# One load of the query, key and value weights for the first two token groups, and products stored as whole slabs

## The chip, the cores and the metric

One Trainium2 chip, the same program on its 8 cores. Each core takes 2 of the 16 sequences and shares nothing with the others. The metric is the device time of the slowest core in microseconds.

## What is computed

One layer of a decoder trunk. Cut to what matters (T = 2048 tokens, D = 1024, 256 memory tokens a sequence):

```python
h = rms_norm(x, norm_mix)
qa, ka, va, qg, kg, vg, glr, rg = split(h @ w_in)            # 3088 columns
o_a = moba_attention(qa, ka, va, rp_table)                   # 8 heads of 64, block-sparse, causal
log_a = log_sigmoid(glr @ w_gate_up + b_gate) / 16
o_g = rms_norm(gla_chunked(qg, kg, vg, log_a)) * silu(rg)    # 4 heads, gated linear attention
x = x + concat(o_a, o_g) @ w_out
h, m = rms_norm(x, norm_xattn), rms_norm(mem, norm_mem)
qx = h @ w_xq
kx, vx = split(m @ w_xkv)
x = x + softmax(qx @ kx.T / 16) @ vx @ w_xo                  # 4 heads of 256, per head
h = rms_norm(x, norm_mlp)
x = x + square(relu(h @ w_up)) @ w_down                      # 4096 hidden
return rms_norm(x, norm_final)
```

## The kernel before

A core's 4096 tokens are cut into 8 groups of 512 (four per sequence), a group into four tiles of 128 tokens. A Python planner (`arrange`) writes out one list of jobs. Every engine walks this same list in order and executes its part of each job, with semaphore waits between engines; so the list is the order of work on TensorE (PE), ScalarE (ACT), VectorE (DVE) and the SP queue.

Weights come as slabs of 128 x 8 x 512 (1 MB in bf16). POOL (GpSimd) issues their loads in the order of `P.slabs` (`pool_program`, L1362 on; the load is L1389): each waits for the last matmul that used its slot, and for the slot's store if there was one. There are three slots in `wsl`; from group 1 on the buffer `kmT` is a fourth (`P.ring`). The first loads of a slab read float32 from the input and cast on the way. Once per slab SP stores the bf16 copy to `wcopy` in DRAM (L1359), and later uses reload this copy. For w_in that store is at the first use (L128: `at = 0`), for other weights at the first or second, by row. SP waits for the slab to land, then issues the store (L1358).

The turn of group i of the outer loop is: queries, keys and values of group i (`project_qkv`: `qp`, `kp` at L762, `vp` at L766; slabs of w_in at columns 0, 512 and 1024); the output projection of group i-1 (`op`, L898, two slabs of w_out, the attention half and the linear half of `mixT` as input); the rest of group i's projections (`project_rest`: `lr` L772, `gp`, `vg`, `rp`; three more slabs of w_in); cross attention of group i-1 (L908 to L926), its MLP (`up` L934, `dn` L942), and between these, in places handed out by `Filler.slot`, the steps of group i's block attention (`qk` L800, `pv` L811) and linear attention (L826 to L864). `norm1` jobs normalise a tile on ACT and DVE (L967, L1133), `norm2` jobs transpose it on PE (L756) and scale it on DVE into `hAC` (L1136).

The opening differs. Group 0 is projected from `hAC[HA]`. In place of an output projection and the MLP it has the memory stage (`memory_products`): the keys and values of both sequences' memory tokens (`kx`, `vx`, L870) from four slabs of w_xkv, and then two sets of products that replace weights for all later groups: `wk` (L879), w_xq times the keys, and `vw` (L889), the values times w_xo, eight slabs in all, which SP stores to `wcopy` (L1332, L1333, L1337). They are evacuated by ACT and DVE in turn (L1055, L1255; L1064, L1264). Their buffers are two halves of the later part of `VA` (`keep_AB`) and `kmT`. As each half is used three or four times, the evacuation of `wk` from number 16 on, and of `vw` from 0 and from 24 on, waits until the stores before have landed. The four memory tiles land in `VA` too (`m0` to `m2`, and `px`), with SP issuing them after group 0's first query job (L1315). The tiles of group 1's x are loaded one after the other into `xt` and `px` during the memory stage (L1313) and normalised between its projections (`next_norm`). Group 1's queries, keys and values follow with slabs of w_in reloaded from `wcopy`, and the 12 jobs hand out places to group 0's linear attention. The values' evacuation into `VA` waits there for all stores of products.

SP, in order: constants, x of group 0, the store of each new slab, memory tiles, the bias table `t5b` (at group 0's second key job), tiles of x. At group 2 and later, between the MLP of one group and the queries of another: the output stores of three tiles, two loads of x that each wait for an output store (`xload`), then the jobs of the projections, with the fourth output store and two more such loads after the second query job.

## Time and profile before

| | us |
|---|---|
| median of 3 runs | 2162.69 (2161.59 to 2171.02) |
| profiled execution | 2152.28 |
| its span, slowest core (5) | 2150.8 |
| the eight cores' spans | 2130.0 to 2150.8 |
| busy in the span: PE, DVE, ACT | 2006.5, 1102.1, 969.1 |

The rows further below are from the profiled execution, core 5, in us from the start of its span. PE is the matmul part of TensorE, PEld its loading of stationary operands. A row of a timeline gives start, duration, engine, line, operation, output and input, how many, and in brackets the idle time before it with what ended it. Of a DMA issue the duration is that of issuing, not of the transfer. The DMA share is the mean busy share of 16 engines; it can read over 1.

### The profile page before, as it was taken

The numbers are of one execution on the slowest core, as the hardware profiler recorded it, in microseconds if no ns is written. First come the engines' busy times: TensorE is split into PE (matmuls) and PEld (weight loads), VectorE is DVE, ScalarE is ACT, GpSimd is POOL, SyncE is SP. The second block draws the span as 40 slices with busy tenths as digits, with TensorE's granted clock in tenths as the row PEclk, the third lists the DMA queues.
The fourth block names the chain that finished last, engine by engine and source line by source line (L and its number), as shares of the span: only waits on it lengthen the run. The fifth ranks groups of instructions, "written<-read, shape, count | busy, mean of one in ns | idle before, by whom it ended". The sixth has DMA issues, their size and how long they took to land.

```text
span 2150.8 us, 39548 instructions; the slowest of 8 cores (2130.0 to 2150.8 us)
## 1 busy us (share of the span) xinstructions
PE 2006.5 (93%) x12448; PEld 1002.6 (47%) x12448; DVE 1102.1 (51%) x2167; ACT 969.1 (45%) x2101; POOL 146.7 (7%) x247
## 2 busy tenths in 40 slices
PE   3878899999999999999999999999999999999898
PEld 1334454444545445554454445454454444554443
DVE  4267455553555635546366536556355644455434
ACT  2444354334644456454443445444644436545312
POOL 2000001000000000000000000000000000000000
PEclk9899999999999999999999999999999999999999
DMA  9978669984677633336334543336233452334343
GB/s 207 196 146 218 173 113 179 184 227 163 148 179 184 227 118 109 115 122 213 131 129 156 195 156 121 128 132 223 98 130 137 155 180 106 121 118 149 130 146 116
DMA packets 90192, 332.13 MB, mean 154 GB/s; under 512 B 7480, under 2 KB 47816, under 8 KB 61328
## 3 DMA queue, kind: packets, MB, share of 16 engines
q0 software_dynamic: 70480, 243.62, 42.4%
q1 hardware_dynamic: 19520, 85.98, 11.6%
q8 instruction: 116, 1.90, 0.4%
q14 instruction: 76, 0.62, 0.1%
HBM read 322.32 MB, written 50.33 MB: 173 GB/s over the span
## 4 chain that ended last, share of the span: by engine, by line
PE 74%; DMA 10%; DVE 6%; ACT 5%; issue 5%; ACTq 0%; DVEq 0%; SPq 0%; POOLq 0%
PE pbank L942 18%; PE pbank L934 17%; PE pbank L762 8%; PE pbank L898 5%; PE pbank L800 5%; PE pbank L908 4%; PE pbank L926 4%; PE pbank L766 3%; DMA sb_wsl<-w_up 3%; PE pbank L811 3%; DMA sb_wsl<-w_in 3%; DMA sb_wsl<-w_out 2%; PE pbank L756 2%; DMA wcopy<-sb_VA 1%; ACT sb_xn L967 1%
## 5 line engine op out<-in xcount | busy, mean ns | idle before, releaser
L1013 ACT ACTIVATE sb_PT<-pbank 128x512 bf16<-128x512 f32 (+3 forms) x640 | 328.4, 533 | 431.9 <-DVE pbank L1190 326.1
L934 PE MATMUL pbank<-sb_hAC,sb_wsl 128*128 128x512 bf16 (+2 forms) x2112 | 452.8, 361 | 8.0 <-DMA sb_wsl<-w_up 5.4
L1283 DVE SCALAR_TENSOR_TENSOR sb_x<-pbank,sb_stat,sb_x 128x512 f32<-128x512 f32 x256 | 191.4, 749 | 175.7 <-PE pbank L942 175.3
L942 PE MATMUL pbank<-sb_wsl,sb_big 128*128 128x512 bf16 x1152 | 267.7, 379 | 7.9 <-DVE sb_big L1295 7.8
L934 PEld LDWEIGHTS pbank<-sb_hAC,sb_wsl 128*128 128x128 bf16 x2112 | 186.7, 98 | 189.3 <-issue 17.6
L1295 DVE TENSOR_TENSOR sb_big<-sb_rtmp 128x512 bf16<-128x512 bf16 x256 | 108.8, 425 | 318.4 <-ACT sb_rtmp L1081 317.7
L1081 ACT ACTIVATE sb_rtmp<-pbank 128x512 bf16<-128x512 f32 x256 | 152.3, 597 | 189.6 <-PE pbank L934 186.4
L800 PE MATMUL pbank<-sb_QTx,sb_KTx 73*128 73x512 bf16 (+3 forms) x640 | 219.5, 352 | 1.3 <-ACT sb_PT L1013 0.6
L942 PE MATMUL pbank<-sb_kmT,sb_big 128*128 128x512 bf16 x896 | 207.1, 379 | 1.9 <-DMA sb_kmT<-w_down 1.5
L762 PE MATMUL pbank<-sb_hAC,sb_wsl 128*128 128x512 bf16 x800 | 184.6, 385 | 8.1 <-DMA sb_wsl<-w_in 6.6
L811 PEld LDWEIGHTS pbank<-sb_VA,sb_PT 128*128 128x128 bf16 x2176 | 142.7, 98 | 102.1 <-issue 13.0
L811 PE MATMUL pbank<-sb_VA,sb_PT 128*128 128x65 bf16 x2176 | 170.4, 194 | 6.9 <-ACT sb_PT L1013 6.7
L1190 DVE TENSOR_TENSOR pbank<-pbank,sb_t5b 128x256 f32<-128x256 f32 (+1 forms) x304 | 111.2, 375 | 114.4 <-PE pbank L800 113.5
L942 PEld LDWEIGHTS pbank<-sb_wsl,sb_big 128*128 128x128 bf16 x1152 | 105.5, 97 | 127.5 <-issue 16.7
L1389 POOL DMA_DIRECT2D sb_wsl<-wcopy x146 | 78.6, 538 | 1257.2 <-PE pbank L934 402.0
L1136 DVE TENSOR_TENSOR sb_hAC<-pbank,sb_vecs 128x1024 bf16<-128x1024 bf16 x100 | 121.6, 1216 | 29.9 <-PE pbank L756 29.7
L766 PE MATMUL pbank<-sb_wsl,sb_hAC 128*128 128x512 bf16 x512 | 118.3, 384 | 14.0 <-DMA sb_wsl<-w_in 14.0
L762 PEld LDWEIGHTS pbank<-sb_hAC,sb_wsl 128*128 128x128 bf16 x800 | 77.4, 99 | 104.3 <-issue 18.2
L908 PE MATMUL pbank<-sb_hAC,sb_wsl 128*128 128x512 bf16 (+2 forms) x496 | 117.5, 383 | 6.3 <-DVE sb_hAC L1136 4.3
L942 PEld LDWEIGHTS pbank<-sb_kmT,sb_big 128*128 128x128 bf16 x896 | 81.6, 98 | 88.6 <-issue 2.6
L1286 DVE TENSOR_TENSOR sb_x<-pbank,sb_x 128x512 f32<-128x512 f32 x120 | 80.7, 685 | 65.6 <-PE pbank L898 39.3
L756 PE MATMUL pbank<-sb_ident_b,sb_xn 128*128 128x128 bf16 x800 | 63.9, 225 | 33.6 <-DVE sb_xn L1133 33.6
(166 smaller groups left out, 2233.3 us busy)
## 6 DMA issues: line engine op xcount, KB each, us to landing
sb_wsl<-wcopy POOLq DMA_DIRECT2D x146, 1024.0 KB, 5.3
sb_kmT<-wcopy POOLq DMA_DIRECT2D x45, 1024.0 KB, 5.3
wcopy<-sb_wsl SPq DMA_DIRECT2D x19, 1024.0 KB, 10.0
out<-sb_x SPq DMA_DIRECT2D x32, 512.0 KB, 7.3
sb_x<-x SPq DMA_DIRECT2D x28, 512.0 KB, 9.3
sb_xt<-x SPq DMA_DIRECT2D x27, 512.0 KB, 6.4
sb_wsl<-w_up POOLq DMA_DIRECT2D x12, 1024.0 KB, 18.8
sb_kmT<-w_down POOLq DMA_DIRECT2D x8, 1024.0 KB, 16.1
```

Of the source, the lines that this page charges most:

```text
L762: i = e.matmul(bank[:, :], wk[:, k, j.c * 128:(j.c + 1) * 128], hAC[:, HA, k, :], start=k == 0, stop=k == 7)
L766: i = e.matmul(bank[:, :], hAC[:, HA, k, tsl], wk[:, k, :], start=k == 0, stop=k == 7)
L800: e.matmul(bank[:, j.c:512], KTx[0:73, j.h, tsl], QTx[0:73, j.h, j.c:512], start=True, stop=True).then_inc(S["qk.pe"], 1)
L811: i = e.matmul(bank[:, q * 65:(q + 1) * 65], PT[:, j.n % 4, q * 128:(q + 1) * 128], VA[:, j.t, j.h // 2, v0:v0 + 65], start=j.t == 0 and q ...
L908: i = e.matmul(bank[:, c0:c1], wk[:, k, cb * 128:(cb + 1) * 128], hAC[:, HC, k, c0:c1], start=k == 0, stop=k == 7)
L934: i = e.matmul(bank[:, c0:c1], wk[:, k, cb * 128:(cb + 1) * 128], hAC[:, HC, k, c0:c1], start=k == 0, stop=k == 7)
L942: i = e.matmul(bank[:, :], big[:, k, tsl], wk[:, k, :], start=k == 0, stop=k == 7)
L1013: e.activation(PT[:, j.n % 4, j.c:512], bank[:, j.c:512], AF.Exp).then_inc(S["ex.act"], 1)
L1081: e.activation(rtmp[:, j.n % 2, :], bank[:, :], AF.Relu).then_inc(S["up.act"], 1)
L1136: e.tensor_tensor(hAC[:, j.dst, :, j.col:j.col + 128], pbh[j.b].rearrange("p (a b) -> p a b", b=128), gains[j.c].unsqueeze(2).to_broadcast ...
L1190: e.tensor_tensor(bank[:, na:nb], bank[:, na:nb], t5b[:, j.h, off:off + nb - na], ALU.add).then_inc(S["t5.dve"], 1)
L1283: e.scalar_tensor_tensor(xs, bank[:, :], stat[:, r2:r2 + 1], xs, ALU.mult, ALU.add).then_inc(S["dn.dve"], 1)
```

## The change

The query, key and value slabs of w_in are loaded once for groups 0 and 1 together (`project_first_two`): queries, keys and values of group 0, then, from the same three slots, those of group 1. The tiles of group 1 are loaded to four buffers of their own after the third slab has landed (`xsecond`), and normalised among the value jobs of group 0. The next use of these slabs, at group 2, reads float32 again, and it is there that they are stored to `wcopy`. Group 0's normalised tokens now lie in `hAC[HC]`, group 1's in `hAC[HA]`, memory's in a new buffer `hM`; group 1's queries lie in a part of `VA` (`QTx2`). `VA` has 66 columns a head in place of 192 for two, `KTx` is laid out by group, so that whole slabs are contiguous: the products `wk` and `vw` and the memory tiles use the key buffers of groups 2 and 3, `hAC[HC]`, `hM` and `kmT`. A product of `wk` is evacuated as two copies of half the width. The rows of block indicators are loaded by two DMAs for groups 0 and 1, and two more later. The second memory value projection comes before the second set of key products. The bias table and the memory tiles are loaded after group 1's tiles. At group 1 no slab of w_in for queries, keys or values is loaded, and kmT comes last in the ring.

```diff
-        at = 0 if name == "w_in" else row % 2
+        at = (1 if c0 < 1536 else 0) if name == "w_in" else row % 2
...
+    def project_first_two():
+        n0 = P.n_of("norm2")
+        a = [dict(s=0, g=g) for g in range(2)]
+        w = [P.slab("w_in", 512 * c) for c in range(3)]
+        for c in range(4):
+            P.add("qp", bank=P.pool(), frees=("qp.act", "qp.dve"), w=w[0], c=c, xn=n0, **a[0])
+        for c in range(4):
+            P.add("kp", bank=P.pool(), frees=("kp.act", "kp.dve"), w=w[1], c=c, **a[0])
+        for t in range(4):
+            P.add("vp", bank=P.pool(), frees=("vp.act",), w=w[2], t=t, **a[0])
+            norm1("pre", 0, 1, t, ("xt", "px", "h0", "h1")[t])
+            if t:
+                norm2(0, HA, t - 1)
+        norm2(0, HA, 3)
+        n1 = P.n_of("norm2")
+        for c in range(4):
+            P.add("qp", bank=P.pool(), frees=("qp.act", "qp.dve"), w=w[0], c=c, xn=n1, **a[1])
+        P.add("memload")
+        for c in range(4):
+            P.add("kp", bank=P.pool(), frees=("kp.act", "kp.dve"), w=w[1], c=c, **a[1])
+        for t in range(4):
+            P.add("vp", bank=P.pool(), frees=("vp.act",), w=w[2], t=t, **a[1])
...
         project("vx", 1024)
+        project("vx", 1536)
         keys(1)
-        project("vx", 1536)
         values(0)
         values(1)
...
     P.add("start", s=0)
     xload(0, 0, 1, 2, 3)
...
         if t:
-            norm2(0, HA, t - 1)
-    norm2(0, HA, TT - 1)
+            norm2(0, HC, t - 1)
+    norm2(0, HC, TT - 1)
     f = None
...
-            steps = project_qkv(i, f.slot if i == 1 else nothing)
-            next(steps)
             if i == 0:
-                P.add("memload")
-            if i >= 2:
-                last_fin(i - 2)
-            next(steps)
-            if i == 1:
+                project_first_two()
+            elif i == 1:
                 P.totals[0] = f.end()
-                P.add("ones")
-                P.ring = [3] + P.ring
-            for _ in steps:
-                pass
+                heads_across()
+                P.ring = P.ring + [3]
+            else:
+                if i == 2:
+                    P.add("ones", at=P.n_of("qk"))
+                for n, _ in enumerate(project_qkv(i, nothing)):
+                    if n == 0:
+                        last_fin(i - 2)
         else:
...
-                norm2(1 if ci >= 0 else 3, HC, t)
+                norm2(1 if ci >= 0 else 3, HC if ci >= 0 else HM, t)
                 if ci < 0 and t < 2:
-                    norm1("mem", 1, 0, t, ("m2", "px")[t])
+                    norm1("mem", 1, 0, t, ("m2", "m3")[t])
...
-            def next_norm(k):
-                if k % 2 == 1 and k < 8:
-                    norm2(0, HA, k // 2)
-                elif k < 8:
-                    norm1("x", 0, 1, k // 2, ("xt", "px")[k // 2 % 2])
-            memory_products(f.slot, next_norm)
+            memory_products(f.slot)
             f.end_attention()
             continue
...
-        KTx = sb("KTx", [128, 8, T], BF16)
-        VA = sb("VA", [128, NT, 4, 192], BF16)
-        VA5 = VA[:, :, :, :].rearrange("p a h (e d) -> p a h e d", d=64)
+        KTx = sb("KTx", [128, NG, 8, G], BF16)
+        VA = sb("VA", [128, NT, 8, 66], BF16)
...
+        hM = sb("hM", [128, 8, G], BF16)
+        h_in = [hAC[:, HA], hAC[:, HC], hM[:, :, :]]
+        hM_f = hM[:, :, :].rearrange("p a b -> p (a b)").bitcast(F32)
+        QTx2 = VA[:, :, :, :].rearrange("p a h d -> p (a h d)")[:, 8 * 528:8 * 528 + 4096].rearrange("p (h c) -> p h c", c=G)
...
-        keep_AB = VA[:, :, :, :].rearrange("p a h d -> p (a h d)")[:, 3072:11264].rearrange("p (s k c) -> p s k c", s=2, c=512)
...
-        keep_vw = {(0, 0): keep_AB[:, 0], (0, 1): keep_AB[:, 1], (1, 0): kmT[:, :, :], (1, 1): keep_AB[:, 0]}
+        keep_wk = {(0, 0): KTx[:, 2], (0, 1): KTx[:, 3], (1, 0): hAC[:, HC], (1, 1): hM[:, :, :]}
+        keep_vw = {(0, 0): KTx[:, 2], (0, 1): KTx[:, 3], (1, 0): kmT[:, :, :], (1, 1): hAC[:, HC]}
...
-        VA_f = VA[:, :, :, :].rearrange("p a h d -> p (a h d)")[:, 3072:9216].bitcast(F32)
+        K_f = KTx[:, :, :, :].rearrange("p g h c -> p (g h c)")[:, 2 * 4096:4 * 4096].bitcast(F32)
         tile_in = {"xt": xt[:, :], "px": px[:, :, :].rearrange("p a b -> p (a b)").bitcast(F32),
-                   "m0": VA_f[:, 0:D], "m1": VA_f[:, D:2 * D], "m2": VA_f[:, 2 * D:3 * D]}
+                   "h0": hM_f[:, 0:D], "h1": hM_f[:, D:2 * D]}
+        for m in range(4):
+            tile_in["m%d" % m] = K_f[:, m * D:(m + 1) * D]
         rlx = sb("rlx", [128, G], F32)
...
+                h_of = h_in[HC if gi == 0 else HA]
+                q_of = QTx2 if gi == 1 else QTx
...
-                            e.wait_ge(S["blk"], 128)
+                            e.wait_ge(S["blk"], 32)
+                        if gi == 2:
+                            e.wait_ge(S["blk2"], 32)
...
-                    e.copy(KTx[0:64, 2 * j.c, j.g * G:(j.g + 1) * G], bank[0:64, :]).then_inc(S["kp.act"], 1)
+                    e.copy(KTx[0:64, j.g, 2 * j.c, :], bank[0:64, :]).then_inc(S["kp.act"], 1)
...
-                    if j.n == 4:
-                        e.wait_ge(S["keepA"], 64)
-                        e.wait_ge(S["keepB"], 48)
...
                     e.copy(vmT[:, j.c, :], bank[:, :]).then_inc(S["vx.act"], 1)
                 elif j.kind == "wk" and j.n % 2 == 0:
-                    if j.n == 16:
-                        e.wait_ge(S["keepA"], 16)
-                        e.wait_ge(S["keepB"], 16)
                     e.wait_ge(S["wk.pe"], j.n + 1)
-                    e.copy(keep_AB[:, :, j.t, j.h * MEM:(j.h + 1) * MEM],
-                           bank[:, :].rearrange("p (s m) -> p s m", s=2)).then_inc(S["wk.act"], 1)
+                    for s in range(2):
+                        i = e.copy(keep_wk[j.c, s][:, j.t, j.h * MEM:(j.h + 1) * MEM], bank[:, s * MEM:(s + 1) * MEM])
+                    i.then_inc(S["wk.act"], 1)
...
-                        e.wait_ge(S["keepA"], 32)
-                        e.wait_ge(S["keepB"], 32)
+                        e.wait_ge(S["kept0"], 16)
+                    if j.n == 8:
+                        e.wait_ge(S["kept1"], 16)
                     if j.n == 24:
-                        e.wait_ge(S["keepA"], 48)
+                        e.wait_ge(S["kept2"], 16)
                     e.wait_ge(S["vw.pe"], j.n + 1)
                     e.copy(keep_vw[j.c, j.s][:, j.t, :], bank[:, :]).then_inc(S["vw.act"], 1)
...
-                        e.tensor_scalar(QTx[64:96, :, :], c31[64:96, :].unsqueeze(2).to_broadcast([32, 8, G]), row_mul, row_add,
-                                        ALU.mult, op1=ALU.add)
-                        e.memset(VA5[:, 0:4, :, 1, :], 1.0)
+                        for q in (QTx, QTx2):
+                            e.tensor_scalar(q[64:96, :, :], c31[64:96, :].unsqueeze(2).to_broadcast([32, 8, G]), row_mul,
+                                            row_add, ALU.mult, op1=ALU.add)
+                        e.memset(VA[:, 0:8, :, 64:65], 1.0)
...
-                    e.wait_ge(S["keepA"], 64)
-                    e.wait_ge(S["keepB"], 48)
-                    e.memset(VA5[:, 4:NT, :, 1, :], 1.0).then_inc(S["ones.dve"], 1)
+                    e.wait_ge(S["qk.pe"], j.at)
+                    e.memset(VA[:, 8:NT, :, 64:65], 1.0).then_inc(S["ones.dve"], 1)
...
+                    if (j.dst, j.c) == (HC, 1) and j.n < 20:
+                        e.wait_ge(S["kept7"], 16)
...
+                elif j.kind == "xsecond":
+                    e.wait_ge(S["w2"], 16)
+                    for t, buf in enumerate(("xt", "px", "h0", "h1")):
+                        e.dma_start(out=tile_in[buf], in_=x_d[0, G + t * 128:G + (t + 1) * 128, :]).then_inc(S[buf], 16)
                 elif j.kind == "memload":
-                    e.wait_ge(S["qp.pe"], 1)
-                    for m, buf in enumerate(("m0", "m1", "m2", "px")):
+                    e.wait_ge(S["h1"], 16)
+                    e.dma_start(out=t5b[:].rearrange("p a b -> p (a b)"), in_=t5_d).then_inc(S["t5in"], 16)
+                    for m in range(4):
                         src = mem_d[m // 2, m % 2 * 128:(m % 2 + 1) * 128, :]
-                        e.dma_start(out=tile_in[buf], in_=src).then_inc(S[buf], 16)
+                        e.dma_start(out=tile_in["m%d" % m], in_=src).then_inc(S["m%d" % m], 16)
...
-                elif j.kind == "kp" and j.n == 1:
-                    e.dma_start(out=t5b[:].rearrange("p a b -> p (a b)"), in_=t5_d).then_inc(S["t5in"], 16)
...
                 elif j.kind == "keepwk":
                     e.wait_ge(S["wk.act"], 8 * (j.c + 1))
                     e.wait_ge(S["wk.dve"], 8 * (j.c + 1))
-                    e.dma_start(out=wcopy_d[P.known["wk", (0, j.c)]], in_=keep_AB[:, 0]).then_inc(S["keepA"], 16)
-                    e.dma_start(out=wcopy_d[P.known["wk", (1, j.c)]], in_=keep_AB[:, 1]).then_inc(S["keepB"], 16)
+                    for s in range(2):
+                        e.dma_start(out=wcopy_d[P.known["wk", (s, j.c)]],
+                                    in_=keep_wk[j.c, s]).then_inc(S["kept%d" % (2 * j.c + s)], 16)
                 elif j.kind == "keepvw":
...
+        def blk_rows(g):
...
                 if i == 3:
-                    for h in range(8):
-                        e.dma_start(out=KTx[64:73, h, :], in_=blk_d).then_inc(S["blk"], 16)
+                    for g in range(2):
+                        e.dma_start(out=KTx[64:73, g, :, :], in_=blk_rows(g)).then_inc(S["blk"], 16)
...
-                    e.wait_ge(S["keepD"], 16)
+                    e.wait_ge(S["kept6"], 16)
                 if name == "wk" and c0 == (0, 0):
-                    e.wait_ge(S["keepA"], 64)
-                    e.wait_ge(S["keepB"], 48)
-                    e.wait_ge(S["keepD"], 16)
+                    for n in range(8):
+                        e.wait_ge(S["kept%d" % n], 16)
+                    for g in range(2, 4):
+                        e.dma_start(out=KTx[64:73, g, :, :], in_=blk_rows(g)).then_inc(S["blk2"], 16)
```

## Rows read from the trace of the kernel before

**Rows 1.** The page: its head, and the DMA shares in 40 slices.

```profile
span 2150.8 us, 39548 instructions; the slowest of 8 cores (2130.0 to 2150.8 us)
...
DMA  9978669984677633336334543336233452334343
```

**Rows 2.** Stages: us, busy PE, PEld, DVE, ACT, POOL, granted clock, DMA share, GB/s.

```profile
0.00:60.00 60.00, 27.26 (x119) 12.46 (x120) 21.69 (x30) 13.24 (x27) 12.49 (x20) 0.89 1.02 206
...
100.00:200.00 100.00, 80.26 (x475) 39.55 (x476) 61.97 (x127) 49.94 (x115) 6.31 (x9) 0.93 0.82 175
...
0.00:230.60 230.60, 162.70 (x884) 77.87 (x884) 117.48 (x216) 88.90 (x196) 24.63 (x36) 0.93 0.94 193
...
230.60:246.00 15.40, 15.27 (x81) 7.24 (x82) 7.25 (x11) 4.67 (x12) 0.53 (x1) 0.89 0.33 88
...
340.00:430.00 90.00, 83.45 (x524) 42.41 (x523) 48.21 (x104) 35.76 (x79) 8.02 (x9) 1.00 1.10 183
...
430.00:500.00 70.00, 64.55 (x367) 30.68 (x366) 39.04 (x95) 26.09 (x59) 4.95 (x9) 0.95 0.85 227
```

**Rows 3.** Waits of PE up to 330 us: total, times, longest.

```profile
PE pbank L756 <- DVE sb_xn L1133: 26.1, 9, 13.5
...
PE pbank L766 <- DMA sb_wsl<-w_in: 14.0, 1, 14.0
...
PE pbank L762 <- DMA sb_wsl<-w_in: 6.6, 3, 4.5
...
PE pbank L879 <- ACT sb_VA L1055: 4.7, 3, 3.5
...
PE pbank L889 <- ACT sb_VA L1064: 4.1, 1, 4.1
...
PE pbank L898 <- DMA sb_wsl<-w_out: 3.8, 1, 3.8
```

**Rows 4.** Groups of PE by line, 100 to 210 us: transposes of normalised tiles.

```profile
L756 PE MATMUL pbank<-sb_ident_b,sb_xn 128*128 128x128 bf16 x32 | 2.4, 218 | 8.6 <-DVE sb_xn L1133 8.6
```

**Rows 5.** PE in order of time: first queries, second w_out slab.

```profile
22.16 9.18 PE L762 MATMUL pbank<-sb_hAC,sb_wsl 128*128 128x512 bf16 x32 [1.48 <-DVE sb_hAC L1136]
...
230.73 3.07 PE L898 MATMUL pbank<-sb_wsl,sb_mixT 128*128 128x512 bf16 x8 [3.81 <-DMA sb_wsl<-w_out]
```

**Rows 6.** The SP queue in order of time: loads of the first tiles.

```profile
1.97 2.38 SPq L1323 DMA_DIRECT2D sb_x<-x  x4
```

**Rows 7.** DVE in order of time: the query rows, the first normalisation.

```profile
4.71 2.40 DVE L1103 TENSOR_SCALAR sb_QTx<-sb_vecs 32x4096 bf16<-32x4096 f32 x1
...
12.59 0.75 DVE L1133 TENSOR_SCALAR sb_xn<-sb_x,sb_stat 128x1024 bf16<-128x1024 f32 x1 [2.11 <-ACT sb_stat L971]
```

**Rows 8.** Groups by form, 98 to 212 us: key products out of PSUM.

```profile
L1255 DVE CAST sb_VA<-pbank 128x512 bf16<-128x512 f32 x16 | 10.8, 687 | 9.3 <-PE pbank L879 4.7 <-DMA wcopy<-sb_VA 4.4
```

**Rows 9.** DMA queues, 340 to 430 us: packets, MB, share of 16 engines.

```profile
q0 software_dynamic: 9994, 10.08, 85.5%
...
q1 hardware_dynamic: 1009, 6.25, 23.8%
```

**Rows 10.** DMA queues, 1000 to 2000 us, where POOL reloads bf16 copies only.

```profile
q0 software_dynamic: 16278, 118.50, 33.6%
```

**Rows 11.** DMA issues, 128 to 130 us: KB, us to landing.

```profile
sb_wsl<-w_xqT POOLq DMA_DIRECT2D x1, 1024.0 KB, 8.1
```

**Rows 12.** DMA issues, 433 to 434 us: the reload issued at 433.59.

```profile
sb_wsl<-wcopy POOLq DMA_DIRECT2D x1, 1024.0 KB, 21.1
```

**Rows 13.** PE in order of time: group 2's queries and keys, w_out.

```profile
459.50 10.52 PE L762 MATMUL pbank<-sb_hAC,sb_wsl 128*128 128x512 bf16 x48
...
485.78 1.89 PE L898 MATMUL pbank<-sb_wsl,sb_mixT 128*128 128x512 bf16 x8 [1.64 <-DMA sb_wsl<-w_out]
```

**Rows 14.** The SP queue in order of time, from 460 us.

```profile
463.05 5.35 SPq L1323 DMA_DIRECT2D sb_x<-x  x2
...
469.62 11.16 SPq L1323 DMA_DIRECT2D sb_x<-x  x2
```

## What the change should do to the time

> **What bounds the kernel now.** I read the page first. The span is 2150.8 us and the line of DMA shares stands at nine tenths or more at both ends of the first quarter and at three to five tenths later [rows 1]. TensorE is over 90% busy nearly everywhere, so only a stage in which it waits can give time. The table of stages says where: up to 230.6 us TensorE is busy for 162.70 us, and for 15.27 of the next 15.4 us, so 178.0 us of work take 246 us and 68 us are idle. In the same 230.6 us the DMA share is 0.94 on average, that is 216.8 us of the 16 engines' time; from 340 to 430 us it is 1.10, which is what this view shows for full engines [rows 2]. Then the waits of TensorE up to 330 us: 26.1 us for normalised tiles, 14.0 for the third slab of w_in, 6.6 for others of w_in, 4.7 and 4.1 for the copying of products that waits for their stores, 3.8 for w_out [rows 3]. Of the 26.1 us, 8.6 belong to the memory stage [rows 4], where the tiles of token group 1 are normalised; the rest, 17.5 us, is the start. So the opening is bound by DMA with TensorE close behind, and the change is about the opening.
>
> The sum is made against the profiled execution (2152.3 us). The timed runs have a median of 2162.7, 10.4 us more. I take differences from the profile and put them on the median.
>
> **The opening, by TensorE.** The change adds no matmul and removes none; it moves 96 matmuls of group 1's queries, keys and values and its four normalisations ahead of the memory stage. So the work is again 178 us.
> - The 17.5 us of the start stay. DVE gets a second filling of the query rows, 2.40 us, and loses most of a memset; the first normalisation has 2.11 us of slack on DVE [rows 7], so I cost it at nothing; without that cover it is 2.4 us less the memset.
> - The wait of 14.0 us for the third slab shrinks. In the profile it is in the queue beside a store of the first slab, four memory tiles, the second store and the bias table; all of these now come later or go. My estimate of its landing is 34 us (first slab used at 22.16 us; two more at 7.3 us each, below, less the part of the second that is under way by then). TensorE ends the keys of group 0 about 38 us (22.16 + 9.18 + 7) [rows 5]: no wait.
> - New: SP asks for the tiles of group 1 only when the third slab has landed. The first group's tiles were asked for from 1.97 us on and its queries began at 22.16 [rows 5, 6]: 20 us, with the first slab beside them; now only the small loads are beside them, so 17. Group 1's queries can begin at about 34 + 17 = 51 us, and TensorE has run out of group 0 at 45: 6 us of idle. Bounds: none, and the 14.0 us of the third slab's wait now [rows 3].
> - The 8.6 us in the memory stage go [rows 4], as do 4.7 and 4.1 (stores now come out of buffers that nothing rewrites soon) and, of the 3.8 for w_out, what the DMA sum below leaves.
> - New there: the linear attention of group 0 had 12 of its 44 places beside group 1's projections; now its 30 steps share 32 places. More of its short chains can be late. No row shows that density; bounds 0 and 9 us (TensorE is idle 20 us of 100 in this stage now, of which about half have other names), I take 3. At the seam, the last head has to be normalised and turned before the output projection with nothing beside it: 2.5 us, bounds 0 and 5.
> - The products of keys are evacuated in two copies of half the width in place of one, 687 ns on DVE [rows 8]: between nothing and one more full copy, 16 times on each of two engines that work side by side, so 0 to 11 us of an engine's time. DVE is busy 61.97 of 100 us in this stage [rows 2], so I take 1 us on the path.
> - Clock: it stands at 0.89 and 0.93 in the opening [rows 2] because of the idle stretches before; I take 5 us less work, bounds 0 and 8.
> Sum: 178 - 5 + 17.5 + 6 + 3 + 2.5 + 1 = 203 us in place of 246, so 43 us.
>
> **The opening, by DMA.** From 340 to 430 us 10.08 MB of casting slabs take 85.5% of 90 us: 8.0 us of engine time per slab of 1.05 MB; the SP queue moves 6.25 MB in 23.8%, 3.6 us per slab stored [rows 9]. At a share of 1.10 a casting slab is 7.3 us of time. A reload of a bf16 copy costs 33.6% of 1000 us over 113 slabs, 3.0 us [rows 10]. The last transfer that the opening waits for is the second w_out slab (TensorE waits for it until 230.73) [rows 5]. Before it the change takes out three stores (10.8) and three reloads (9.0) of w_in. Behind it move one store of w_out, one and a half reloads of w_in and half a store of products, which now lie after it (9.9). 216.8 - 29.7 = 187 us of engine time, at 1.07 per us 175 us. Now 216.8 / 1.07 = 203 leaves 28 us of gaps before 230.7. Gaps in the new order: 4 us of start, about 5 between the bias table and the first free slot (the three slots are held until group 1's projections end), the rest between slabs in the memory stage: I take 18, bounds 10 and 28. So the slab lands at 193 us (185 to 203), and the projection that needs it and ended 15.4 us later ends at 208: 38 us gained (28 to 45).
> The later of the two sums decides: DMA, 38 us.
>
> The Trainium skill, page "DMA: Bandwidth & Descriptors", section "Anatomy of one DMA", fits a transfer as 2.0 us plus its bytes at 436 GB/s. By it a casting slab (2 MiB read) would be 6.8 us alone and 4.8 us of the queue. The nearest row is 8.1 us for the one slab that lands in a half-idle stretch [rows 11], and 8.0 us of engine time [rows 9]; no run here shows 4.8. By the page's rate the DMA sum would be some 50 us shorter and the TensorE sum would decide.
>
> **What is paid later.** The copies of the first three w_in slabs are now stored at the third use (group 2, about 433 us), so three reloads become three casting loads: 3 x (8.0 - 3.0) = 15 us of engine time, and three stores, 10.8 us, in a stretch that is full until then. The reload issued at 433.59 lands after 21.1 us behind two slabs [rows 12]; as a casting load it lands about 459 to 460, and the queries start at 459.50 [rows 13]: 0 to 1 us. The second and third follow at 7.3 us each, and among them come the output stores and x tiles: 2 to 4 and about 3 us late. Then the ring: the second w_out slab takes the slot of the first w_in slab, which must now be stored first. SP can issue that store only behind the x loads that wait for output stores, at 463.05 + 5.35 = 468.4 us [rows 14]; about 10 us later it has landed, where now the w_out load needs only the end of the queries, 459.50 + 7. The slab, needed at 485.78, after a wait of 1.64 already [rows 13], then lands at 492 to 496, against a need that has itself moved to 490: 3 to 6 us, less the 1.64. What is queued behind: POOL's next three slabs, each needed over 15 us later; the stores of the second and third slab behind the last x load at 480.8 [rows 14], whose slots are wanted by loads needed 20 us on. Sum 9 us, bounds 0 and 20. Nothing later is full enough to add (share 0.85 from 430 to 500 us [rows 2]).
> Smaller: eight loads of block rows become two, then two later, beside other work; the same heads are evacuated with another stride; the wait of the first cross normalisation for the last store is over about 8 us before it is reached. Together 0, bounds -1 and 2.
>
> Net: -38 + 9 = -29, rounded to -30 us with the block rows' shorter queue: profiled 2122, on the median 2132.7.
>
> **Rivals.**
> 1. TensorE decides both places, because the DMA gaps close: -43 in the opening, +3 for group 2: -40, 2122.7 on the median. For: group 1's projections feed TensorE while slabs come. Against: share 1.0 in the first 60 us already [rows 2]. The skill's rate would give this one.
> 2. The three slots held too long. Group 1's tiles are asked for late, so the next w_in slab can't be asked for until about 60 us, and all slabs of the memory stage follow on TensorE's heels with the gaps of now (28 us): 28 gained, and group 2 pays 18: -10, 2152.7.
> 3. Slower: DMA bounds not the opening alone but all of 0 to 500 us. Then only its total counts: -10.8 - 9.0 + 15 + 10.8 = +6 us, and the ring's wait of 9 on top: +15, 2177.7. For: the share of 1.10 from 340 to 430. Against: 0.33 from 230.6 to 246, 0.82 from 100 to 200 [rows 2], so there is room for an earlier start to be kept. It decides if the share stays at 1.0 or more between the end of the opening and the first MLP.
> 4. The change doesn't do what it says: the projections of group 1 run early but the memory stage stretches by as much, its linear chains being the bound (bounds above at their ends): 0 to -10.
>
> **How the numbers follow.** Forecast 0.50, rival 1 0.20, rival 2 0.18, rival 3 0.05, rival 4 0.07. Two in ten left out at the ends: from -50 (rival 1 with its bounds) to -8 (rival 2's place): 2113 to 2155. About 0.5%, 10.8 us, is what a measurement can tell from no change. Faster than that: the forecast, rival 1, half of rival 2: 0.83; slower: rival 3, 0.05; within: 0.12.
>
> **What would show it.** Right: no wait of vp for w_in before 60 us; group 1's queries near 51 us; keys of memory near 100; output projection's first wait for w_out a few us, ending near 208; reads of w_in from float32 at about 395 to 415 us with waits of 5 to 12 us in all and a longer wait for w_out. Wrong: group 1's queries after 60 us, a memory stage over 95 us, group 2's waits over 20 us, or a DMA share under 0.9 in the opening with TensorE still waiting.

## The result and the profile after

The changed kernel takes 2168.54 us (median of 20 runs), the kernel before 2162.10 us (20 runs) in the same comparison; the ratio is 1.0029, 95% interval 1.0016 to 1.0042. That is a loss of some 6 us. It is smaller than the 0.5% that the prediction counted as no change, and it lies outside the range of the prediction (2113 to 2155 us). I had forecast 30 us less.

The head of the page and its DMA shares, of the slowest core (7), answer to [rows 1]:

```profile
span 2167.0 us, 39596 instructions; the slowest of 8 cores (2130.6 to 2167.0 us)
...
DMA  9789489994577633335334533336233443334343
```

In this run cores 4 to 7 were granted a mean clock of 0.971 and cores 0 to 3 one of 0.985, so I read stretches on core 0, and compare stage ends as means over all eight cores only up to group 2. My two marks are the first matmul of the low-rank gate (L772, now L795) of group 1, which comes right behind group 0's output projection, and that of group 2, which comes behind group 1's:

| kernel | gate of group 1, us (mean, lowest to highest core) | from there to the gate of group 2, us |
|---|---|---|
| before | 247.6 (242.8 to 252.5) | 246.0 |
| changed | 229.9 (224.9 to 233.7) | 266.7 |
| difference | -17.7 | +20.7 |

The change does bring the opening forward, by 17.7 us instead of 38, and group 2 costs 20.7 us instead of 9. Against [rows 2], which are of core 5, the stages on core 0 (us, busy PE, PEld, DVE, ACT, POOL, granted clock, DMA share, GB/s):

```profile
0.00:60.00 60.00, 36.01 (x178) 17.40 (x179) 31.80 (x41) 20.88 (x47) 9.53 (x12) 0.94 0.82 183
100.00:200.00 100.00, 84.76 (x497) 41.44 (x495) 62.41 (x150) 50.40 (x126) 7.79 (x10) 0.95 0.97 169
0.00:218.00 218.00, 158.98 (x884) 76.89 (x885) 117.72 (x232) 89.32 (x212) 22.04 (x27) 0.93 0.94 175
200.00:218.00 18.00, 0.94 (x5) 0.23 (x4) 0.69 (x1) 0.00 (x0) 0.54 (x1) 0.64 1.08 251
```

TensorE does 36 us of work in the first 60 instead of 27, and 85 instead of 80 in the memory stage. Then it stands: 0.94 us of work in the 18 us before 218.0, with the DMA engines full (1.08). The waits of PE up to 330 us on core 0 name what it stands for, against [rows 3]:

```profile
PE pbank L779 <- DVE sb_xn L1156: 21.9, 8, 13.1
PE pbank L922 <- DMA sb_wsl<-w_out: 17.1, 1, 17.1
PE pbank L894 <- DMA sb_wsl<-w_xkv: 5.0, 1, 5.0
...
PE pbank L785 <- DMA sb_wsl<-w_in: 1.2, 1, 1.2
```

The 14.0 us for the third w_in slab and the 8.8 for product stores are gone; one wait of 17.1 us for the second w_out slab (3.8 before) has taken their place. It is 15.1 to 17.8 us on the eight cores. PE in order of time shows it, with the start of group 1's queries ahead of it [rows 5]:

```profile
54.16 15.96 PE L785 MATMUL pbank<-sb_hAC,sb_wsl 128*128 128x512 bf16 x64 [1.48 <-DVE sb_hAC L1161]
...
198.83 2.11 PE L922 MATMUL pbank<-sb_wsl,sb_mixT 128*128 128x512 bf16 x8
218.00 10.77 PE L922 MATMUL pbank<-sb_wsl,sb_mixT 128*128 128x512 bf16 x40 [17.06 <-DMA sb_wsl<-w_out]
```

TensorE is ready for the projection at 198.8, uses the first slab, and gets the second at 218.00. POOL issued that slab at 189.09, when the last product of the first w_xo slab had freed its slot:

```profile
174.87 0.87 POOL L1424 DMA_DIRECT2D sb_wsl<-w_out  x1 [10.47 <-PE pbank L903]
189.09 0.88 POOL L1424 DMA_DIRECT2D sb_wsl<-w_out  x1 [13.34 <-PE pbank L913]
```

So it is 28.8 us under way; the first, issued at 174.87, lands 22.3 us later, at 197.2. What the engines did meanwhile stands in the table of DMA queues (packets, MB, share of 16 engines) of four stretches of 6 us: 188 to 194, 194 to 200, 200 to 206 and 206 to 212.

```profile
q1 hardware_dynamic: 192, 1.42, 93.8%
q0 software_dynamic: 103, 0.10, 10.3%
...
q1 hardware_dynamic: 202, 1.43, 73.8%
q0 software_dynamic: 339, 0.34, 34.0%
...
q1 hardware_dynamic: 197, 1.47, 84.6%
q0 software_dynamic: 198, 0.20, 21.5%
...
q1 hardware_dynamic: 165, 1.22, 89.6%
q0 software_dynamic: 163, 0.17, 17.9%
```

q1 is SP's queue: here product stores and the store of the first w_out slab, in packets of some 7.5 KB. q0 is POOL's: the casting load, in packets of 1.0 KB. Over these 24 us q0 gets 21% of the engines on average. From 197 to 212 that is 3.4 us of engine time (34.0% of 3 us, 21.5% and 17.9% of 6), and a casting slab needs 8.0 [rows 9]. Only from 212 on, with the stores nearly done (the last lands at 216.1), does q0 have 88.7%. SP's own list shows the stores, seven issued within 20 us, six of products and the one of w_out:

```profile
178.33 0.32 SPq L1363 DMA_DIRECT2D wcopy<-sb_hAC  x1
178.69 0.53 SPq L1363 DMA_DIRECT2D wcopy<-sb_hM  x1
184.72 6.10 SPq L1368 DMA_DIRECT2D wcopy<-sb_KTx  x2
194.32 0.32 SPq L1368 DMA_DIRECT2D wcopy<-sb_kmT  x1
197.81 0.32 SPq L1368 DMA_DIRECT2D wcopy<-sb_hAC  x1
198.23 0.39 SPq L1390 DMA_DIRECT2D wcopy<-sb_wsl  x1
```

The last three of them were issued 5 to 9 us after the slab, and yet landed before its 217.9: at 206.6, 212.0 and 216.1. Their rows in the list of DMA issues (KB, us to landing):

```profile
wcopy<-sb_kmT SPq DMA_DIRECT2D x1, 1024.0 KB, 12.3
...
wcopy<-sb_hAC SPq DMA_DIRECT2D x1, 1024.0 KB, 14.2
wcopy<-sb_wsl SPq DMA_DIRECT2D x1, 1024.0 KB, 17.9
```

Now group 2, PE's waits from 395 to 500 us on core 0:

```profile
PE pbank L922 <- DMA sb_wsl<-w_out: 9.9, 1, 9.9
PE pbank L789 <- DMA sb_kmT<-w_in: 5.9, 1, 5.9
PE pbank L966 <- DMA sb_wsl<-w_down: 3.3, 2, 3.0
PE pbank L785 <- DMA sb_wsl<-w_in: 2.6, 1, 2.6
```

They add up to 21.7 us. The split differs from core to core: cores 3, 4 and 5 have no wait for w_in or w_down there and wait 12.6 to 15.7 us for w_out alone. In the kernel before, core 0 waits 1.2 us for w_out and 0.9 each for w_up and w_down from 380 to 500 us. SP and POOL in order of time show the chain of slot and store, against [rows 14]: the store of the first w_in slab is issued at 455.48, and the w_out slab that takes its slot at 469.06.

```profile
455.48 0.59 SPq L1390 DMA_DIRECT2D wcopy<-sb_wsl  x1
...
469.06 0.89 POOL L1424 DMA_DIRECT2D sb_wsl<-w_out  x1 [25.15 <-DMA wcopy<-sb_wsl]
```

The waits cost a little more than their length. Two windows of the changed kernel, 450 to 475 and 475 to 500 us, have a granted clock of 0.86 and 0.80 (1.00 before), and two runs of 16 matmuls show what that does:

```profile
450.00:475.00 25.00, 16.82 (x95) 7.38 (x96) 9.04 (x36) 4.63 (x9) 0.89 (x1) 0.86 0.85 223
475.00:500.00 25.00, 14.85 (x71) 6.51 (x69) 5.92 (x23) 4.58 (x11) 1.09 (x2) 0.80 0.92 268
```

```profile
452.30 3.61 PE L785 MATMUL pbank<-sb_hAC,sb_wsl 128*128 128x512 bf16 x16 [2.60 <-DMA sb_wsl<-w_in]
...
465.47 6.44 PE L789 MATMUL pbank<-sb_kmT,sb_hAC 128*128 128x512 bf16 x16 [5.88 <-DMA sb_kmT<-w_in]
```

The same amount of work takes 3.61 us after a wait of 2.60 and 6.44 us after one of 5.88. The granted clock from 465 to 472 us is 0.56, that is mostly the lower of TensorE's two levels (1.2 GHz of 2.4).

### The profile page after: what moved, and what is told of

It is laid out like the page before. It is cut to its first block, busy times and chain, and to the rows that moved or that the text cites. A ratio compares the mean times of both kernels' runs of the same rounds, so it can differ in the third digit from the quotient of the medians.

```text
span 2167.0 us, 39596 instructions; the slowest of 8 cores (2130.6 to 2167.0 us)
## 1 busy us (share of the span) xinstructions
PE 2027.7 (94%) x12448; PEld 1006.3 (46%) x12448; DVE 1103.2 (51%) x2184; ACT 969.7 (45%) x2117; POOL 149.6 (7%) x246
## 4 chain that ended last, share of the span: by engine, by line
PE 80%; DVE 6%; issue 5%; ACT 4%; DMA 4%; ACTq 0%; DVEq 0%; SPq 0%; POOLq 0%
PE pbank L966 19%; PE pbank L958 18%; PE pbank L785 10%; PE pbank L922 5%; PE pbank L825 5%; PE pbank L789 4%; PE pbank L932 4%; PE pbank L950 4%; PE pbank L835 3%; DMA sb_wsl<-w_out 2%; PE pbank L779 2%; PE pbank L894 1%; ACT sb_xn L991 1%; DVE sb_hAC L1161 1%; ACT sb_rtmp L1104 1%
## 5 line engine op out<-in xcount | busy, mean ns | idle before, releaser
L958 PE MATMUL pbank<-sb_hAC,sb_wsl 128*128 128x512 bf16 (+2 forms) x2088 | 457.1, 366 | 2.3 <-DVE sb_hAC L1161 1.6
L958 PEld LDWEIGHTS pbank<-sb_hAC,sb_wsl 128*128 128x128 bf16 x2088 | 186.2, 98 | 186.9 <-issue 26.0
L785 PE MATMUL pbank<-sb_hAC,sb_wsl 128*128 128x512 bf16 x1024 | 250.9, 405 | 7.3 <-DVE sb_hAC L1161 3.1
L966 PE MATMUL pbank<-sb_kmT,sb_big 128*128 128x512 bf16 x896 | 211.7, 379 | 7.3 <-DVE sb_big L1322 7.3
L825 PE MATMUL pbank<-sb_QTx,sb_KTx 73*128 73x512 bf16 (+1 forms) x576 | 196.5, 351 | 1.8 <-ACT sb_PT L1037 1.0
L785 PEld LDWEIGHTS pbank<-sb_hAC,sb_wsl 128*128 128x128 bf16 x1024 | 103.1, 103 | 143.1 <-issue 69.0
L1424 POOL DMA_DIRECT2D sb_wsl<-wcopy x137 | 73.6, 537 | 1100.6 <-PE pbank L958 400.7
L922 PE MATMUL pbank<-sb_wsl,sb_mixT 128*128 128x512 bf16 x512 | 121.2, 393 | 28.0 <-DMA sb_wsl<-w_out 27.1
L1161 DVE TENSOR_TENSOR sb_hAC<-pbank,sb_vecs 128x1024 bf16<-128x1024 bf16 x96 | 116.7, 1216 | 23.6 <-PE pbank L779 23.4
L932 PE MATMUL pbank<-sb_hAC,sb_wsl 128*128 128x512 bf16 x480 | 113.8, 381 | 1.9 <-ACT sb_PT L1037 1.9
L789 PE MATMUL pbank<-sb_kmT,sb_hAC 128*128 128x512 bf16 x416 | 97.9, 389 | 5.4 <-DMA sb_kmT<-w_in 5.4
```

The source lines that it names most:

```text
L785: i = e.matmul(bank[:, :], wk[:, k, j.c * 128:(j.c + 1) * 128], h_of[:, k, :], start=k == 0, stop=k == 7)
L789: i = e.matmul(bank[:, :], h_of[:, k, tsl], wk[:, k, :], start=k == 0, stop=k == 7)
L825: e.matmul(bank[:, j.c:512], KTx[0:73, j.t // 4, j.h, j.t % 4 * 128:(j.t % 4 + 1) * 128], q_of[0:73, j.h, j.c:512], start=True, stop=True) ...
L922: i = e.matmul(bank[:, :], mixT[:, k, tsl], wk[:, k, :], start=k == 0, stop=j.kind == "op" and (k == 7 or j.at > 0))
L932: i = e.matmul(bank[:, c0:c1], wk[:, k, cb * 128:(cb + 1) * 128], hAC[:, HC, k, c0:c1], start=k == 0, stop=k == 7)
L958: i = e.matmul(bank[:, c0:c1], wk[:, k, cb * 128:(cb + 1) * 128], hAC[:, HC, k, c0:c1], start=k == 0, stop=k == 7)
```

## The experiments

Each kernel is timed beside the kernel before on the same chip. Where nothing else is said, an edit is to the changed kernel. The marks are means over the eight cores of one profiled run. Only the ratio compares across rows: the kernel before took 2162.1 us in the first comparison and 2142.0 to 2150.8 us in the others.

| kernel | median us | ratio to before (95% interval) | gate of group 1 | on to group 2 | wait for w_out, core 0 (eight cores) |
|---|---|---|---|---|---|
| changed | 2168.5 | 1.0029 (1.0016 to 1.0042) | 229.9 | 266.7 | 17.1 (15.1 to 17.8) |
| stores at first use | 2125.3 | 0.9921 (0.9899 to 0.9943) | 228.2 | 242.8 | 15.0 (15.0 to 17.0) |
| w_out slabs early | 2153.5 | 1.0043 (1.0023 to 1.0064) | 229.8 | 262.7 | 16.6 (13.4 to 17.7) |
| both | 2127.9 | 0.9932 (0.9905 to 0.996) | 228.2 | 242.5 | 14.0 (13.0 to 17.6) |
| before, stores late | 2160.6 | 1.009 (1.0062 to 1.0119) | 240.7 | 262.1 | 2.1 (1.9 to 3.9) |
| thin products | 2133.7 | 0.9944 (not comparable) | 211.9 | 268.3 | none (0 to 2.8) |
| x at second slab | 2126.6 | 0.9924 (0.9899 to 0.9949) | 227.1 | 242.7 | 12.1 (12.1 to 17.2) |
| fourth slab early | 2122.3 | 0.9898 (0.9874 to 0.9922) | 223.5 | 242.8 | 14.8 (13.5 to 16.3) |
| x and fourth slab | 2124.7 | 0.9904 (0.9872 to 0.9937) | 224.2 | 243.0 | 14.8 (14.5 to 16.7) |
| stores behind w_out | 2113.8 | 0.984 (0.9823 to 0.9857) | 212.6 | 244.1 | 3.1 (0 to 3.9) |
| and fourth slab | 2111.3 | 0.9819 (0.9798 to 0.9839) | 212.1 | 244.4 | none (0 to 6.1) |
| stores and reloads behind | 2111.6 | 0.9833 (0.981 to 0.9855) | 210.9 | 243.2 | none (0 to 4.7) |
| all three | 2112.6 | 0.9815 (0.9793 to 0.9837) | 207.5 | 243.4 | 1.0 (0 to 1.2) |

### Where the w_in copies are stored

The first question was group 2. One kernel undoes the late store alone:

```diff
-        at = (1 if c0 < 1536 else 0) if name == "w_in" else row % 2
+        at = 0 if name == "w_in" else row % 2
```

> The changed kernel with one edit: the three shared slabs of w_in are stored to the bf16 copy at their first use again (group 0), so group 2 reloads copies and stores nothing. In the changed kernel the way from the first gate job (lr) of group 1 to that of group 2 takes 265 to 272 us against 244 to 254 before. Theory A (the late store and the casting loads at group 2 are that price): this way falls back to 245 to 252 us, the wait for w_out in group 2 from 9.3 to under 3 us, and the opening keeps its first gate job of group 1 at 228 to 237 us, as the three stores fall into the stretch of about 50 to 64 us where the DMA share is now near zero. Total 15 to 22 us under the changed kernel, about 10 to 18 us under the kernel before. Rival B (the DMA engines bound all of the first 500 us, so a store costs the same wherever it stands): the first gate job of group 1 comes 8 to 12 us later, and the total stays within 6 us of the changed kernel.

The way to group 2 is 242.8 us, 23.9 less than in the changed kernel and 3 less than before the change, and no wait for weights is left in it on core 0. The opening carries three more stores and is no later for it. The price at group 2 is the late store, all of it. This kernel beats both the changed kernel and the one before: the rest of the change is worth 0.8% (0.6 to 1.0).

The mirror image puts the late store into the kernel before:

```diff
-        at = 0 if name == "w_in" else row % 2
+        at = (2 if c0 < 1536 else 0) if name == "w_in" else row % 2
```

> The kernel before with one edit: the three slabs of w_in for queries, keys and values are read from float32 at groups 0, 1 and 2 and stored at group 2, as the changed kernel does at group 2. Theory A (that alone costs at group 2 what the changed kernel pays there): the way between the gate jobs of group 1 and 2 grows from 244 to 254 us by 13 to 25 us; in the opening three stores go and three reloads cast, so the first gate job of group 1 moves by -3 to +5 us; the total is 12 to 25 us over the kernel before (ratio 1.006 to 1.012). Rival C (the changed kernel's loss at group 2 comes from its other order of slots or from its clock): the way stays within 4 us and the total within 6 us.

The way to group 2 grows from 246.0 to 262.1 us, 16.1 of the 20.7 us that the changed kernel pays, so most of the price doesn't depend on the new opening. On core 0 PE waits, between 400 and 505 us:

```profile
PE pbank L898 <- DMA sb_wsl<-w_out: 13.6, 1, 13.6
```

Its opening ends 7 us earlier than before, which is more than the expectation allowed (3 earlier to 5 later). Three stores that stood beside the first slabs have left it; that they are the cause was not tested apart.

### What the wait of 17 us in the opening hangs on

First the slot. This kernel lets both w_out slabs be asked for one behind the other, by giving the memory keys' buffer (slot 3) to the ring as soon as the key products have read it, and keeping the last two products elsewhere:

```diff
-        keep_vw = {..., (1, 0): kmT[:, :, :], (1, 1): hAC[:, HC]}
+        keep_vw = {..., (1, 0): hAC[:, HC], (1, 1): hM[:, :, :]}
...
         keys(1)
+        P.ring = P.ring + [3]
         values(0)
```

> The changed kernel with one edit: the second set of value products goes to the buffers of group 0's normalised tokens and of memory, so that kmT is free as fourth slot when the key products are done; both slabs of w_out are asked for there (about 174 us), the second of them some 14 us earlier than in the changed kernel. Theory A (the wait of 17 to 18 us for w_out in the opening is there because its second slab is asked for only when a slot is free, and the projections of group 1 that used to cover this load are gone): the wait falls to 3 to 8 us and the total by 10 to 15 us against the changed kernel. Rival B (it is the amount of work in the DMA queues before that slab): it lands at most 4 us earlier, the wait stays at 12 us or more, the total falls by under 5 us.

POOL issues them at once, but the second one takes 41.6 us to land; its row in the list of DMA issues (KB, us to landing), and the projection on core 0:

```profile
171.69 0.87 POOL L1428 DMA_DIRECT2D sb_wsl<-w_out  x1 [11.09 <-PE pbank L903]
172.55 0.89 POOL L1428 DMA_DIRECT2D sb_kmT<-w_out  x1
```

```profile
sb_kmT<-w_out POOLq DMA_DIRECT2D x1, 1024.0 KB, 41.6
```

```profile
214.28 0.58 PE L922 MATMUL pbank<-sb_kmT,sb_mixT 128*128 128x512 bf16 x1 [16.61 <-DMA sb_kmT<-w_out]
```

Asked for 16.5 us earlier, it lands 3.7 us earlier and is waited for as long, which is rival B of the expectation. The late slot alone isn't the cause. With the stores at first use as well, the earlier slot still adds nothing:

> Both edits together. Theory A: gains add up, 25 to 35 us under the changed kernel, 20 to 28 us under the kernel before (ratio 0.987 to 0.991). Rival B (one DMA budget): under 10 us below the changed kernel, no more than 4 below the kernel before.

The median, 2127.9 us, is that of the stores at first use alone within the intervals, and the wait on core 0 is 14.0 us.

Then the stores. This kernel stores and reloads one eighth of each product slab, so that the cross-attention of all groups computes with wrong products; only its opening counts.

```diff
-    e.dma_start(out=wcopy_d[...], in_=keep_wk[j.c, s])
+    e.dma_start(out=wcopy_d[...][:, 0:1, :], in_=keep_wk[j.c, s][:, 0:1, :])
...
+    if name in ("wk", "vw"):
+        src, dst = src[:, 0:1, :], dst[:, 0:1, :]
```

> The changed kernel, with the product slabs (keys times w_xqT, values times w_xo) stored and later loaded as one eighth of themselves: seven eighths of the products never reach the later groups, so only the opening may be compared. Theory A (the wait of 17 us for the second w_out slab in the opening is the work queued in the DMA engines before it): eight stores lose 7/8 of 3.6 us of engine time each, 25 us in all; the slab, still asked for near 186 to 189 us, lands within 10 to 14 us instead of 29, the wait falls from 17 us to under 6, and the first gate matmul of group 1 starts at 214 to 221 us on cores 0 to 3 instead of 228 to 234. Rival B (the slab is late because its slot comes free late and because a casting load has a long way of its own, whatever is queued): landing 20 us or more after its issue, wait of 12 us or more, group 1's gate matmul not before 226 us.

The second w_out slab is issued at 181.51 on core 0 and lands 11.4 us later, before TensorE wants it:

```profile
sb_wsl<-w_out POOLq DMA_DIRECT2D x1, 1024.0 KB, 11.4
```

```profile
191.25 10.74 PE L922 MATMUL pbank<-sb_wsl,sb_mixT 128*128 128x512 bf16 x47
```

The projection runs without a break, and the mark of group 1 is at 211.9 us, 18 us earlier; on cores 0 to 3 it is at 205.0 to 212.2, below the 214 to 221 that I had expected. No core waits more than 2.8 us for w_out. Without seven eighths of the product stores the wait is gone, so it takes them to make it. The way to group 2 stays at 268.3: this kernel still stores w_in late.

### Whether the idle DMA time near 55 us is a loss

In the changed kernel the DMA share is 0.12 between 50 and 62 us on core 0, and my rival 2 put the loss there. Storing w_in at first use already fills that stretch (share 0.95) without moving the end of the opening by more than 1.7 us. Two kernels put loads there that are needed, both with w_in stored at first use. One asks for group 1's tiles earlier:

```diff
                 elif j.kind == "xsecond":
-                    e.wait_ge(S["w2"], 16)
+                    e.wait_ge(S["w1"], 16)
```

> The changed kernel with the w_in slabs stored at their first use, and the four token tiles of group 1 asked for once the second w_in slab has landed, not the third. Theory A (the DMA engines' time decides the opening, and the stretch near 52 to 60 us in which they stand idle with every slot held is lost for good): group 1's queries start 5 to 8 us earlier, the slots come free that much earlier, and the opening ends 3 to 8 us earlier than with the stores at first use alone (first gate matmul of group 1 at 218 to 226 us on cores 0 to 3 instead of 223 to 226); total 2118 to 2124 us at a kernel before of 2143, ratio 0.988 to 0.991. Rival B (the tiles only push the third slab back by their own bytes, 2 MB): third slab at 38 us or later, no gain, ratio 0.991 to 0.995.

The ratio is rival B's, but not for its reason. SP asks at 26.43 instead of 33.4, yet group 1's queries begin at 54.37 on core 0 (53.80 with the stores at first use alone, 54.16 in the changed kernel). There is no wait for the third slab either. What comes last before these queries is the normalising and transposing of the tiles, which stands in the job list among and behind group 0's value projections. On core 0 of the changed kernel the last tiles land at about 41 us and are read from 46.8 on: the tiles were never late.

The other loads the fourth w_in slab into the idle buffer of the memory keys:

```diff
         w = [P.slab("w_in", 512 * c) for c in range(3)]
+        P.ring = [3] + P.ring
...
                 slot, last = P.slot[i]
+                if i == 3:
+                    e.wait_ge(S["h1"], 16)
```

> The changed kernel with the w_in slabs stored at their first use, and the fourth w_in slab loaded into the buffer of the memory keys, which is empty until they are made, as soon as group 1's token tiles have landed. Theory A (idle DMA time at 52 to 60 us is lost budget): one slab of 8 us of engine time moves into that gap, each later slab is asked for one slot, about 7 us, earlier, and the opening ends 5 to 9 us earlier than with the stores at first use alone: w_out wait 15 to 17 us falls to 7 to 11, ratio 0.987 to 0.990. Rival B (the slots' own turn decides: each slot is handed on by TensorE, and what is queued before the w_out slab is the same): wait 13 us or more, ratio 0.991 to 0.995.

The outcome is mixed. The ratio, 0.9898, is in the range of theory A, but its interval overlaps that of the stores at first use alone. The wait for w_out on core 0 is 14.8 us (15.0 without the early slab), which is rival B's number; the mark of group 1 is 4.7 us earlier (223.5 against 228.2). POOL issues the second w_out slab at 180.24 instead of 183.09: TensorE reaches the products a little sooner, and the wait behind stays. And both:

> Both of these: token tiles of group 1 asked for after the second slab, and the fourth slab into the memory keys' buffer. Theory A: the idle stretch is about 10 us long and can be filled once, so the two don't add up: opening 6 to 11 us earlier than with the stores at first use alone, ratio 0.986 to 0.989. Rival B (neither gap nor tiles matter): ratio 0.991 to 0.995. If TensorE's work became the bound they would add up until the wait for w_out, 15 us, is gone.

224.2 us, ratio 0.9904: nothing beyond the fourth slab alone. Filling the idle stretch of DMA near 50 us buys 4.7 us at most, and not the wait near 215.

### The same work in another order

If the stores make the wait, it must go when they are only moved. Three product stores whose buffers nobody wants soon (`hM` and the two in `KTx`) are issued once the second w_out slab has landed, and no longer where they were; w_in is stored at first use.

```diff
             ws = (P.slab("w_out", 0), P.slab("w_out", 512))
+            if ci == 0:
+                P.add("keeplate", at=ws[1])
...
+                elif j.kind == "keeplate":
+                    e.wait_ge(S["w%d" % P.slot[j.at][0]], P.arrival[j.at])
+                    e.dma_start(out=wcopy_d[P.known["wk", (1, 1)]], in_=keep_wk[1, 1]).then_inc(S["kept3"], 16)
+                    for s in range(2):
+                        e.dma_start(out=wcopy_d[P.known["vw", (s, 0)]],
+                                    in_=keep_vw[0, s]).then_inc(S["kept%d" % (4 + s)], 16)
```

> The changed kernel with the w_in slabs stored at their first use, and three of the eight product stores (the last slab of the keys' products and the first two of the values' products) issued only once the second w_out slab has landed: the same work, in another order. Theory A (what is queued ahead of the second w_out slab in the DMA engines sets its landing): three stores of 3.6 us of engine time come off the 12 to 17 us wait, so the wait for w_out falls to 3 to 8 us, group 1's first gate matmul comes 8 to 11 us earlier than with the stores at first use alone, at 212 to 219 us on cores 0 to 3, and nothing later gives it back: total 2113 to 2119 us at a kernel before of 2143, ratio 0.986 to 0.989. Rival B (the stores then hold up the reloads of w_in and the product slabs of group 0's cross-attention, and the time is given back within group 1): opening earlier, way from group 1 to group 2 longer by as much, ratio 0.991 to 0.994.

The ratio is 0.984, below the 0.986 that I had expected as the best. No core waits more than 3.9 us for w_out, and on four cores that wait is gone. The second w_out slab lands 14.8 us after its issue (26.7 with the stores at first use alone). In the 6 us from 188 on, the first of the four stretches shown above, SP's queue has no row at all, and in the next 6 us POOL's queue has 90.0% of the engines and SP's 25.2%. The landing, and PE:

```profile
sb_wsl<-w_out POOLq DMA_DIRECT2D x1, 1024.0 KB, 14.8
```

```profile
203.82 10.48 PE L924 MATMUL pbank<-sb_wsl,sb_mixT 128*128 128x512 bf16 x39 [3.06 <-DMA sb_wsl<-w_out]
```

The mark of group 1 comes 15.6 us earlier than with the stores at first use alone, more than the 8 to 11 us that three stores are worth as engine time. The way to group 2 is 244.1 us against 242.8: almost nothing is given back.

Two further steps in the same direction: the fourth slab early on top,

> The same, and the fourth w_in slab loaded early into the memory keys' buffer as well. The early fourth slab alone brought 1 to 3 us. Theory A: its gain and that of the later stores add up until TensorE's own work is the bound, so 1 to 4 us less than with the later stores alone, ratio 0.984 to 0.988. Rival B (as above): 0.989 to 0.992.

and, without it, the two w_in reloads held until the w_out slab has landed:

```diff
+                if i == 1 + [s[0] for s in P.slabs].index(("w_out", 512)):
+                    e.wait_ge(S["w%d" % P.slot[i - 1][0]], P.arrival[i - 1])
```

> The kernel with three product stores behind the second w_out slab, and the two w_in reloads that are issued beside that slab (3.0 us of engine time each) held on GpSimd until it has landed too. Theory A (queue ahead of the slab): 3 to 6 us more off the wait, down to 0 to 4 us, so 2 to 4 us less in total than with the later stores alone, if the reloads still land before the gate matmuls of group 1, some 14 us later; ratio 0.985 to 0.988. Rival B: the reloads are late for group 1's projections, a wait for w_in of 3 us or more appears there, and the total is no better than with the stores alone.

They bring the ratio to 0.982 and 0.983, both better than their theories A had allowed. The wait for w_out is gone on core 0, but it is up to 6.1 us on the others with the fourth slab early and up to 4.7 us with the reloads held. Against the stores behind w_out alone the intervals overlap, so neither step is shown to help. Finally everything together:

> The changed kernel with the w_in slabs stored at first use, the fourth w_in slab loaded early, three product stores behind the second w_out slab and the two w_in reloads behind it as well. In the kernel without the last of these, two cores had no wait for w_out above 1 us and group 1's first gate matmul at 206 to 215 us. Theory A (TensorE is now the bound of the opening, as the TensorE sum of the prediction had it, 203 us to the end of the projection): nothing is left to gain in order, first gate matmul at 204 to 212 us, waits for w_out under 2 us on every core, total 0 to 3 us less than without it, ratio 0.980 to 0.984. Rival B (the DMA queue still decides on most cores): 4 us or more less, ratio under 0.980; or, if the reloads come late for group 1's projections, more than without it, ratio over 0.984.

```profile
PE pbank L927 <- DMA sb_wsl<-w_out: 1.0, 1, 1.0
```

The mark of group 1 is at 203.9 to 211.1 us, and no core waits for w_out for more than 1.2 us. Of the first 206 us on core 0 TensorE is busy for 169.2, and 21.4 of the rest are waits for normalised tiles: what bounds this opening is TensorE's own work and the tiles. The DMA share is 0.96, so the engines are hardly behind. The ratio is 0.9815, against 0.9819 without the last step: the profile shows the opening 5 us shorter, the timings can't tell it. It and the two kernels ahead of it are the fastest here, and beat the kernel before by 1.7 to 1.9%.

## Why the prediction was wrong

**What held.** The third w_in slab was not waited for. Group 1's queries began at 54 us (51 predicted), but that number is near by luck: I had them wait for the loads of the tiles, and what came last was the normalising among group 0's value jobs. The waits for product stores went, and with them the 8.6 us of normalisation in the memory stage [rows 4]. The cost of the late store was put in the right place by the right mechanism: three casting loads, then the w_out slab behind slot and store. And the TensorE sum, 203 us, is near: with the three product stores moved the opening ends at 212.6 us on average, and with the fourth slab and the reloads moved too at 207.5.

**The step that failed in the opening** is the DMA sum: "Behind it move one store of w_out, one and a half reloads of w_in and half a store of products, which now lie after it (9.9)". Little of this moved behind: the store of w_out and all product stores landed before the slab, and of the two reloads, which landed at 221.5 and 224.4, a part moved before 218 too. Core 0 has a DMA share of 0.94 up to 218.0 us, 205 us of engine time, where I had 187; if only the 10.8 + 9.0 us of w_in had gone from 216.8, it would be 197. So even with the 9.9 us left in, the flow was 8 us short. Most of these 8 us are in SP's queue: it moves 20.18 MB in 31.3% of 218 us, 68 us of engine time, where on core 5 of the kernel before it moved 23.32 MB in 31.2% of 230.7, 72 us. Taking out 3.1 MB saved 4 us and not 10.8; why a megabyte costs more here stays open. With the gaps (below) that accounts for the landing: 18 us more engine time (205 for 187) is 17 us at 1.07 per us, and 8 us more of gaps make it 25 us later than the 193 of the sum.

Why these stores were still in front is a matter of a neighbour that I didn't name. Before the change, group 1's projections stood between the memory stage and the output projection. In the 21.2 us in which the w_out slab was then under way, SP's queue had 16.6% of the engines (153 packets, with 2171 of POOL's) on core 5 and POOL's 91.3%. The change moves these projections ahead, so that the output projection follows directly upon the products, and the load that it waits for runs beside their stores: SP's queue has 74 to 94% there. I had costed the move of the projections as a gain of feeding and not as the loss of a cover.

**Why a sum of flow could not give it.** I let the slab land when the work before it is done, in whatever order. The landings show that the engines don't go by order of issue, as three stores issued after the slab landed before it. The queue tables show how they share: by packets, 197 to 198, and 165 to 163, while both queues have work. The kernel with both w_out slabs early shows it for longer: from 184 to 204 us on core 0, 665 packets of SP's queue with 85.4% of the engines and 705 of POOL's with 22.4%. A store's packet is worth four to five of the casting load's in engine time (84.6% for 197 packets against 21.5% for 198, 3.9 to 1; 89.6% for 165 against 17.9% for 163, 4.9 to 1). So a casting slab beside stores gets about a fifth of the engines. The Trainium skill, page "DMA: Bandwidth & Descriptors", section "Queues, rings and completion order", has the rule: each engine goes round its queues and takes a packet from each in turn. The trace agrees from 200 to 212 us; from 188 to 194 SP's queue has nearly two packets for each of POOL's (192 to 103), and from 194 to 200, 202 to 339. Worked by shares, the landing comes out: 3.4 us of engine time from 197 to 212, the other 4.6 at 88.7% of the engines by 217.2; it was used at 218.0. That it comes so close is in part luck, as the 1.21 MB in 463 packets that POOL's queue moved from 212 to 218 hold some of the reload behind the slab. This sharing was the thing to weigh in the prediction. I weighed the rate of a transfer, which decided nothing. What the experiments show is that the stores make the wait; that their large packets do it is read from these tables, and a slab in packets of another size was not tried.

**Gaps.** I took 18 us of gaps. Core 0 has 218 us less 205 / 1.07, that is 26, inside the bounds of 10 to 28. But gaps near 55 us are not what the slab waits for: the kernel that fills them gains 4.7 us, with the wait unchanged. Rival 2 came nearest stage by stage (opening 28 us gained, group 2 18 us paid); by the total rivals 3 (+15) and 4 (0 to -10) were nearer to the measured +6 than its -10. Its mechanism, slots held too long, is there (the fourth w_in slab is asked for at 63.78 us), but the early fourth slab shows that it is worth 4.7 us and not the 17.

**The term that was mis-sized at group 2** is "Sum 9 us, bounds 0 and 20"; measured 20.7. Of w_in I expected 5 to 8 us, and the waits are 8.5 (2.6 and 5.9). The w_out wait is 9.9 where I had 3 to 6. The waits for w_down are 3.3 us, which I had at nothing ("each needed over 15 us later" looked only behind the w_out slab, not ahead of it). And the clock, costed for the opening, was not costed here: 16 matmuls take 6.44 us instead of 3.61 after the wait for the third slab. Two terms past their upper ends, and two left out. On cores 3 to 5 the w_out wait of 12.6 to 15.7 us is nearly the whole price.

**Net.** -17.7 + 20.7 = +3 us at the mark of group 2, and the timed loss is 6. On cores 0 to 3, whose mean clock is nearly the same in both profiled runs (0.987 and 0.985), the mark of group 2 comes 5.3 us later on average and the end of the span 6.0: there the two stages hold nearly all of the loss, and the later groups add under 1 us. On cores 4 to 7 the mark comes 0.8 us later and the end 15.2, at a clock of 0.971 instead of 0.986; whether the kernel before would have had that clock beside it is not on record. One more slip, in the chances: those for faster add up to 0.79 (0.50, 0.20 and half of 0.18), not 0.83, which leaves 0.16 for no change.

## What to carry to other kernels

When a stage is moved, ask what it stood in front of: its matmuls were also the time in which the next stage's weights came in. The wait for a load was not priced here by the bytes asked for before it, but by what shared the engines with it from issue to landing; look at the packets of each queue in that stretch. Stores of results that nobody needs soon are worth trying behind the load that TensorE needs next, even when they were ready first: here that order alone was worth 0.8%.

## What I had not expected of the hardware

A casting load from GpSimd's queue lets nearly all stores on SP's queue go ahead of it, also those issued after it. The same 1 MB slab landed 11.4 us after its issue with thin stores, 14.8 us with three stores held back, 26.7 to 28.8 us beside all of them, and 41.6 us when two such slabs were asked for together ahead of them. Holding back three stores, 10.8 us of engine time, took 11.9 us off its landing, about their own time, and 15.6 us off the opening. That a load issued 16.5 us earlier landed only 3.7 us earlier (wait 16.6 instead of 17.1 us) was new to me too.
